# Ten modulation items are multiplied inside the retention stage instead of during attention

### What does this kernel compute?

```python
for l in range(2):
    sh1, sc1, g1, sh2, sc2, g2 = jnp.split(silu(c) @ ada_w[l] + ada_b[l], 6)          # ada_w[l]: 1024 x 6144
    csh1, csc1, cg1, csh2, csc2, cg2 = jnp.split(silu(c_ctx) @ ada_w[l] + ada_b[l], 6)
    h, hc = modulate(x, sh1, sc1), modulate(ctx, csh1, csc1)
    p, pc = h @ w_in[l], hc @ w_in[l]            # three groups of heads
    att = window_attention(p, pc)                # softmax, with rotary positions and a sink
    ret = bidirectional_retention(p, pc)         # decayed scores, then a layer norm
    cnv = conformer_conv(p)                      # 31 taps over 256 channels
    x = x + g1 * (concat(att, ret, cnv) @ w_out[l])
    ...                                          # the same for ctx in layer 0
    x = x + g2 * channel_mixer(modulate(x, sh2, sc2))   # dense SwiGLU, then top-2 of 8 experts
```

### What was edited?

Of the 24 items of group 1, 6 are multiplied inside layer 0's retention, and of the 16 of group 2, 4 inside layer 1's. They are added up in the bank `OB`, which otherwise holds the attention's results; VectorE copies it to the new tile `row_early` before `turn_qk` writes the bank, and TensorE waits for that copy. The early items use the two `raw` slots only. The fold adds both parts of the rows, with one more matmul for each of its four columns of blocks.

```diff
-ADA_ITEMS = ((2, 1, 2, 1, 2, 1, 2, 1, 2, 2, 2, 2, 2, 2, 0, 0), (2, 3, 2, 3, 2, 2, 2, 0))
+ADA_ITEMS = ((1, 1, 1, 1, 1, 1, 1, 1, 2, 2, 2, 1, 1, 2, 0, 0), (2, 2, 1, 2, 2, 1, 2, 0))
+RETENTION_ITEMS = ((1, 1, 0, 0, 1, 1, 0, 0, 2, 0), (1, 1, 0, 2, 0))
...
+        _, row_early = phase(("gap_row_early", 88 * KB, F32), ("row_early", SLICE, F32))
...
+        IN_RETENTION = [0] + [ADA_FIRST[layer + 1] + sum(RETENTION_ITEMS[layer]) for layer in range(DEPTH)]
...
-                    ada_item(layer, s, half, ADA_SLOTS[n % 4] if group else n % RAW)
+                    early = sum(RETENTION_ITEMS[group - 1]) if group else 0
+                    ada_item(layer, s, half, n % RAW if not group else ADA_SLOTS[n % 2] if n < early else ADA_SLOTS[(n - early) % 4])
...  in ada_product
-                opening, closing = n == ADA_FIRST[group], n + 1 == ADA_FIRST[group + 1]
+                early = n < IN_RETENTION[group]
+                opening = n in (ADA_FIRST[group], IN_RETENTION[group])
+                closing = n + 1 in (ADA_FIRST[group + 1], IN_RETENTION[group])
...
-                b = rows_bank[group]
+                b = OB if early else rows_bank[group]
...  in fold_rows
                     nc.tensor.matmul(out, row[group][:, j * P:(j + 1) * P], fold, start=True, stop=False)
+                    if group:
+                        nc.tensor.matmul(out, row_early[:, j * P:(j + 1) * P], fold, start=False, stop=False)
...  in retention on TensorE
+                items_in = iter(RETENTION_ITEMS[layer])
...
                 for s in ((0, 1) if layer == 0 else (0,)):
                     for _ in range(pieces):
                         next(conv)
+                    for _ in range(next(items_in)):
+                        ada_product()
                     scores(s, 0)
                     scores(s, 1)
...
                         for _ in range(pieces):
                             next(conv)
+                        for _ in range(next(items_in)):
+                            ada_product()
                         apply(s, h, outs)
                 assert next(conv, None) is None
+                after(rows_out)
                 turn_qk(layer)
...  on VectorE
+            def ada_rows_early(group):
+                dve.wait_ge(ada_used, IN_RETENTION[group])
+                nc.vector.tensor_copy(row_early[:, :], OB[:, :]).then_inc(rows_out, 1)
...  in retention on VectorE
+                ada_rows_early(layer + 1)
                 conv_value(1)
```

### What does the profiler show before the change?

How to read it: one execution, slowest core, us unless ns; L and a number is a source line. 1 busy time by engine, 2 the same in 40 slices (tenths; PEclk the granted TensorE clock), 3 DMA queues, 4 the chain that set the end, 5 groups by cost and what they waited for, 6 DMA issues and landing times.

```text
span 1917.4 us, 23772 instructions
## 1 busy us (share of the span) xinstructions
PE 1822.6 (95%) x8964; PEld 1480.7 (77%) x8964; DVE 1339.3 (70%) x1280; ACT 1050.9 (55%) x1009; POOL 119.9 (6%) x126
## 2 busy tenths in 40 slices
PE   4999899999999999987999999999999999999996
PEld 2986578888888888576888788888888888888885
DVE  2579645333323367756888888889888898898886
ACT  3334644322222153545777776777776776777774
POOL 1123600000000012400000000000000000000000
PEclk8999989999999999997999999999999999999999
DMA  8325823532342234735999999999999999999994
GB/s 291 126 88 207 303 75 78 140 96 86 95 109 83 74 97 132 258 138 175 370 332 354 358 340 345 368 346 354 369 328 362 351 361 359 338 354 352 353 367 154
DMA packets 245911, 472.85 MB, mean 247 GB/s; under 512 B 10546, under 2 KB 60564, under 8 KB 245804
## 3 DMA queue, kind: packets, MB, share of 16 engines
q1 hardware_dynamic: 241712, 468.14, 68.9%
q10 hardware_dynamic: 4092, 3.20, 0.6%
HBM read 470.26 MB, written 1.05 MB: 246 GB/s over the span
## 4 chain that ended last, share of the span: by engine, by line
PE 48%; DMA 21%; DVE 16%; ACT 8%; issue 5%; POOL 2%; SPq 0%; DVEq 0%; ACTq 0%; POOLq 0%
PE bank L543 13%; PE bank L545 13%; PE bank L544 13%; DMA raw<-in_moe_w_gate_dram 10%; DVE parts L1707 9%; ACT parts L1409 6%; DMA raw<-in_moe_w_down_dram 5%; DMA raw<-in_moe_w_up_dram 4%; DMA raw<-in_ada_w_dram 2%; PE bank L561 1%; PE bank L1047 1%; POOL gb L1663 1%; DVE parts L1692 1%; PE bank L790 1%; DVE ACC L2180 1%
## 5 line engine op out<-in xcount | busy, mean ns | idle before, releaser
L1707 DVE TENSOR_TENSOR parts<-raw,parts 128x2048 fp32r<-128x2048 f32 x336 | 764.9, 2289 | 115.0 <-ACT parts L1409 113.9
L1409 ACT ACTIVATE parts<-raw 128x2048 fp32r<-128x2048 f32 x336 | 642.7, 1919 | 260.4 <-DMA raw<-in_moe_w_up_dram 94.9
L543 PE MATMUL bank<-parts,XEr 128*128 128x512 f32 x896 | 357.2, 399 | 8.7 <-DVE parts L1707 6.3
L545 PE MATMUL bank<-parts,XEr 128*128 128x512 f32 x896 | 350.1, 391 | 0.0
L544 PE MATMUL bank<-parts,XEr 128*128 128x512 f32 x896 | 349.4, 390 | 0.0
L1270 ACT ACTIVATE parts<-raw 128x2048 fp32r<-128x2048 f32 (+1 forms) x62 | 113.2, 1831 | 270.2 <-PE bank L545 250.0
L1692 DVE TENSOR_TENSOR parts<-raw,parts 128x2048 fp32r<-128x2048 f32 (+1 forms) x62 | 135.8, 2194 | 138.2 <-ACT parts L1270 137.9
L543 PEld LDWEIGHTS bank<-parts,XEr 128*128 128x128 f32 x896 | 168.7, 188 | 49.9 <-DVE parts L1707 10.3
L545 PEld LDWEIGHTS bank<-parts,XEr 128*128 128x128 f32 x896 | 168.5, 188 | 36.6
L544 PEld LDWEIGHTS bank<-parts,XEr 128*128 128x128 f32 x896 | 168.9, 188 | 32.6
L543 PE MATMUL bank<-parts,HTr 128*128 128x512 f32 x448 | 175.6, 392 | 1.3 <-DVE HTr L1707 0.8
(11 more groups left out here) (245 smaller groups left out, 2289.7 us busy)
## 6 DMA issues: line engine op xcount, KB each, us to landing
raw<-in_moe_w_gate_dram SPq DMA_DIRECT2D x112, 1024.0 KB, 7.2
raw<-in_moe_w_up_dram SPq DMA_DIRECT2D x112, 1024.0 KB, 7.2
raw<-in_moe_w_down_dram SPq DMA_DIRECT2D x112, 1024.0 KB, 6.7
raw<-in_ada_w_dram SPq DMA_DIRECT2D x28, 1024.0 KB, 8.0
more<-in_ada_w_dram SPq DMA_DIRECT2D x20, 1024.0 KB, 7.7
raw<-in_w_in_dram SPq DMA_DIRECT2D x12, 1024.0 KB, 5.1
raw<-in_ffn_w_gate_dram SPq DMA_DIRECT2D x22, 512.0 KB, 4.0
raw<-in_ffn_w_up_dram SPq DMA_DIRECT2D x22, 512.0 KB, 5.4
```

What stands on the lines that cost most here:

```text
L543: nc.tensor.matmul(out, st[0], mv[0], start=start, stop=False)
L545: return nc.tensor.matmul(out, st[1], mv[0], start=False, stop=stop)
L1409: nc.scalar.activation(parts[:, n % PARTS, 0, :], raw[:, r, :], ACT.Copy).then_inc(hi_ready, 1)
L1707: return nc.vector.tensor_tensor(out, a, b, op)
```

### How fast was the old version?

| | |
|---|---|
| time, median of 3 runs | 1915.99 us (1913.6 to 1918.01) |
| profiled execution, its own time | 1919.19 us |
| its span | 1917.4 us |
| granted TensorE clock, mean | 0.982 |
| TensorE matmul busy | 1822.6 us (95%) |
| VectorE / ScalarE / GpSimd busy | 1339.3 / 1050.9 / 119.9 us |
| DMA | 472.85 MB, mean 247 GB/s |

### Did it help?

Slower: a run takes 0.57% more time than it did.

The change made the kernel slower: 1926.27 us median (1923.17 to 1928.19) against 1915.99 us, a ratio of 1.0057 with a 95% interval from 1.0039 to 1.0074, or 7.5 to 14.2 us. The prediction was 1919.8 us, from 1914 to 1924: the direction was right, the forecast change was less than half of the measured one, and the time lies above the range.

What follows compares the result with a forecast made beforehand. TensorE was to bound retention and layer 0's later attention, GpSimd its first half, a TensorE-and-load chain layer 1's attention. Layer sums of +5.0 and about -0.3 us, less a little for overlaps, gave 1919.8 us (1914 to 1924).

Steps and rivals of the forecast that it cites:

- Retention's items are added in full: Both layers' retention: about 0.93 us per item, six adding 5.6 us in layer 0 and four adding 3.7 us in layer 1.
- Four of layer 0's six return nothing, two return 1.85 us: Layer 0's attention: four items leave the half where TensorE waits, returning nothing; two leave the full half, returning 1.85 us.
- Layer 1's attention returns all four items and the wait for a load, 5.25 us: Layer 1's attention: four removed items return 3.7 us, and the 1.55 us wait for one modulation load goes.
- The fold gains 1.3 us in each layer: Fold of each layer: four added matmul pairs of at most 0.40 us lengthen it by about 1.3 us.
- The rival, by which loads near the DMA limit set the first part's pace: Layer 0's attention, first half: loads set the pace, so moving six items gives about 1910 us; chance of faster 0.14.
- The margin: Whole kernel: a little taken off the summed +4 to +5 us for overlaps that couldn't be seen.

Runs made afterwards that it cites:

- before: The kernel without the change, with all these items multiplied in attention; 1915.99 us median.
- after: The kernel with the change in both layers, against the kernel without it; 1926.27 us median, ratio 1.0057.

### Why was the prediction right in direction and wrong in size?

The main cause: ten items were moved from stretches in which TensorE waits, or in which another chain is nearly as long, to retention, where TensorE is full. In retention they cost 6.46 us in layer 0 and 4.22 us in layer 1, 10.7 us in all, read off the moment at which the queries are turned. The shorter attentions gave back 0.94 and 2.70 us. The fold's new matmuls and stretches at half clock made up the rest, so that TensorE reached the router 11.3 us late, and the kernel measured 10.3 us slower. With the same ten items left out of attention and multiplied nowhere, the time did not move (ratio 1.0002, 0.9983 to 1.0021).

- *Retention's items are added in full.* Right, with too small a price. The prediction took 0.93 us for an item, half of a pair. Most stand alone, and one alone pushes what follows back by 1.0 to 1.1 us: the predicted 5.6 + 3.7 us were 6.46 + 4.22 us, 1.4 us more.
- *Four of layer 0's six return nothing, two return 1.85 us.* Right in kind: 0.94 us came back. The first part's pace is GpSimd's: its first add of a convolution product was 6.83 us later, its reciprocal root for the retention's norm followed 26.7 us behind as before, and VectorE, which waits for that root, went on 6.86 us later. The two items from the second part gave back 1.72 us, and TensorE lost 0.75 us of it in that part to longer stretches at half clock than in before. With all six taken from the second part, where TensorE is full, layer 0's attention returned 4.28 us and the kernel took 1922.35 us, 3.9 us under the change.
- *Layer 1's attention returns all four items and the wait for a load, 5.25 us.* This is the step that failed. It returned 2.70 us. The load wait did go, and TensorE had made up 4.6 us by the fourth step of attention; there it had to wait for ScalarE's exponential, which stood behind convolution products that waited for GpSimd's adds. These adds start 11.0 us behind the turn of the queries in both kernels, so the retention items delay them as much as TensorE, and they don't get shorter with the items. The prediction took the chain of waits of before, which showed only TensorE and a load, for the only limit. In before that exponential began 3.94 us before TensorE came to use it, in after 0.94 us before: the second chain left 3.0 us of room, and that was all that could be returned. With ten items left out and nothing in retention the same attention returned 2.90 us, no more. With half of GpSimd's adds left out in both kernels the four items returned 5.33 us, which is the predicted sum.
- *The fold gains 1.3 us in each layer.* Too large: its four new matmul pairs cost 0.88 and 0.89 us.
- *The clock was left out.* Ahead of layer 1's retention TensorE ran 3.3 us at 0.50 of its clock where before ran at 1.00, which cost 1.67 us; at the start of layer 1's output projection the half clock lasted longer than before's, which cost 0.83 us. The first stretch isn't the moved items' doing as such: a kernel with nothing in retention and ten items left out had it (+1.65 us), and so had before with half of GpSimd's adds, whose items all stand where before has them (+1.67 us), while the kernel with the change in layer 0 alone didn't. What sets it off is open, and each kernel has one trace only; the mean clock of before alone went from 0.977 to 0.983 in 25 runs.
- *The rival, by which loads near the DMA limit set the first part's pace,* fell: the DMA share there went from 0.96 to 0.74 and the part kept its length, 40.06 us against 40.04 us.
- *The margin.* The terms summed to 4.7 us, and the forecast took off almost 1 us for unseen overlaps. The traces have 10.9 us from retention to the router: 1.4 us more for the items, 0.9 us less returned in layer 0, 2.55 us less in layer 1, and 1.3 us more for fold and clock together. What had been left unseen cost time. With the first two of these the forecast would have come to 1922.1 us, within its range; the 2.55 us of layer 1's attention are what takes it out.

One point was settled only in part: in layer 0, halving GpSimd's adds didn't make the first part's items worth something. VectorE and TensorE are both busy for about nine tenths of that part then; neither was made shorter by itself to see whether it sets the pace.

The Trainium skill, in "Perfetto Trace Analysis", section "Optimization Strategy", says that kernels whose most-contended engine changes over time may gain from interleaving those regimes. The traces here agree only by halves: DMA work did move to an idle stretch, but the matmuls that came with it moved to the stretch in which TensorE was already busy 28.50 of 28.50 us.

### What carries over to other kernels?

Before moving work, name for both places the engine that is full: a move from a waiting engine's stretch into one without a wait costs all of it, whatever it does for the DMA engines. The chain of waits names one limit. Look for the other chains that feed the same engine, and for how long their results stand ready before they are used: that room (3.0 us here) is the most that shortening the first chain can return. When totals scatter by more than the effect, compare the moment at which an engine reaches the same instruction in two traces.

### What did the runs show of the hardware?

VectorE slows beside GpSimd's adds: a 128x1024 multiplication of two tiles took 2.28 us beside full adds (1.28 us each), 1.75 us beside half-sized ones (0.73 us each), and 1.23 us after GpSimd's adds had ended. The Trainium skill, in "SBUF — State Buffer", section "SBUF: two separate sides", says that a VectorE instruction with two SBUF inputs and a GpSimd instruction that reads SBUF take a shared port pair by an exclusive lock that is held for the whole instruction; these durations agree, as the 1.05 and 0.52 us that were added are each under the length of one add. So halving the adds quickens VectorE as well as GpSimd, and which share of the 8.7 us in layer 0's attention comes from either was not measured.

The granted clock fell in other places in after than in before. Before was at 1.00 from 165 to 200 us in layer 0's attention, after at 0.50 from 179.2 to 182.6 us and at 0.51 from 192.8 to 196.3 us. Ahead of the first, TensorE had been idle for 1.93 us, ahead of the second for 0.73, 0.70 and 0.35 us; before was idle for 1.93 us at the same step and for up to 0.72 us at later ones, and kept its clock, so these idle times don't explain the fall. The halved clock cost nothing in these two stretches, as TensorE was not what held that part up (40.06 us against 40.04 us).
